# A decoder layer on eight cores: w_pe moved behind w_down, the last w_pg units waited for by halves, one output transfer for each piece

**Trace summary.** One profiled execution on the slowest core, in us unless ns is written; L12 is line 12 of the kernel. 1 busy time (PEld: TensorE's weight loads), 2 busy tenths in 40 slices (PEclk: granted clock), 3 DMA queues, 4 the chain that ended last, 5 costly groups with the idle time before them and its releaser, 6 DMA issues.

```text
span 290.2 us, 4494 instructions; the slowest of 8 cores (287.3 to 290.2 us)
## 1 busy us (share of the span) xinstructions
PE 268.2 (92%) x1743; PEld 204.5 (70%) x1743; DVE 170.9 (59%) x305; ACT 154.7 (53%) x259; POOL 71.1 (24%) x60
## 2 busy tenths in 40 slices
PE   0689999999999999999899999999999999999880
PEld 0468887998899998679889999654646466633350
DVE  0088281937677233387785718999997975400243
ACT  2594535354475014447667675988989693510110
POOL 0036000599998000910000000400430603100000
PEclk9959999999999999999999999999999999999996
DMA  6998945444533228699427799999999999999931
GB/s 160 305 302 231 288 144 146 147 150 145 148 104 105 83 90 189 164 272 253 151 81 245 239 291 343 300 348 285 327 312 293 296 365 309 321 316 340 326 106 36
DMA packets 45013, 65.70 MB, mean 226 GB/s; under 512 B 2019, under 2 KB 29291, under 8 KB 44991
## 3 DMA queue, kind: packets, MB, share of 16 engines
q1 hardware_dynamic: 43615, 63.39, 70.1%
q10 hardware_dynamic: 1376, 2.01, 3.4%
HBM read 65.11 MB, written 0.29 MB: 225 GB/s over the span
## 4 chain that ended last, share of the span: by engine, by line
PE 76%; DVE 7%; DMA 6%; ACT 5%; issue 3%; POOL 0%; ACTq 0%; SPq 0%; DVEq 0%
PE bank L793 51%; PE bank L945 7%; PE bank L893 5%; DMA raw_ring<-in_w_in 4%; DMA b_keys<-in_c_pad 3%; DVE w_lo L555 3%; PE bank L747 2%; PE bank L1057 2%; PE bank L689 2%; ACT w_hi L1107 2%; PE bank L735 1%; PE bank L924 1%; PE bank L702 1%; DVE values L1433 1%; PE bank L934 1%
## 5 line engine op out<-in xcount | busy, mean ns | idle before, releaser
L793 PE MATMUL bank<-w_hi,h_parts 128*128 128x256 f32 (+2 forms) x368 | 65.2, 279 | 0.0
L793 PE MATMUL bank<-h_parts,w_hi 128*128 128x512 f32 x160 | 52.4, 410 | 1.2 <-DVE h_parts L1597 1.2
L793 PEld LDWEIGHTS bank<-w_hi,h_parts 128*128 128x128 f32 (+1 forms) x368 | 52.5, 174 | 1.5 <-issue 0.2
L555 DVE TENSOR_TENSOR w_lo<-raw_ring,w_hi 128x2048 fp32r<-128x2048 f32 (+1 forms) x14 | 31.4, 2240 | 34.4 <-ACT w_hi L1107 21.1
L793 PE MATMUL bank<-w_lo,h_parts 128*128 128x256 f32 (+2 forms) x184 | 50.0, 274 | 0.0
L793 PEld LDWEIGHTS bank<-h_parts,w_hi 128*128 128x128 f32 x160 | 30.1, 195 | 7.5 <-DVE w_lo L555 1.4
L793 PE MATMUL bank<-h_parts,w_lo 128*128 128x512 f32 x80 | 32.3, 404 | 0.0
L793 PEld LDWEIGHTS bank<-w_lo,h_parts 128*128 128x128 f32 (+1 forms) x184 | 31.7, 172 | 0.0
L1797 POOL TENSOR_TENSOR act_t<-conv_y 128x128 f32<-128x128 f32 x11 | 14.7, 1340 | 51.7 <-DVE conv_y L1466 51.7
L1107 ACT ACTIVATE w_hi<-raw_ring 128x2048 fp32r<-128x2048 f32 x14 | 26.8, 1911 | 0.0
L1466 DVE SCALAR_TENSOR_TENSOR conv_y<-bank,conv_cols,conv_y 128x64 f32<-128x64 f32 x88 | 20.6, 278 | 8.9 <-ACT conv_y L1173 8.0
(11 more groups left out here) (244 smaller groups left out, 526.5 us busy)
## 6 DMA issues: line engine op xcount, KB each, us to landing
raw_ring<-in_w_in SPq DMA_DIRECT2D x10, 1024.0 KB, 6.9
raw_late<-in_w_up SPq DMA_DIRECT2D x6, 1024.0 KB, 10.6
raw_ring<-in_w_up SPq DMA_DIRECT2D x6, 1024.0 KB, 11.8
raw_more<-in_w_up SPq DMA_DIRECT2D x4, 1024.0 KB, 7.0
raw_ring<-in_w_in SPq DMA_DIRECT2D x6, 512.0 KB, 6.8
raw_ring<-in_w_out SPq DMA_DIRECT2D x3, 1024.0 KB, 5.5
raw_more<-in_w_down SPq DMA_DIRECT2D x3, 1024.0 KB, 13.0
raw_ring<-in_w_down SPq DMA_DIRECT2D x3, 1024.0 KB, 15.0
```

What stands on the lines that cost most here:

```text
L555: ins = eng.tensor_tensor(lo_of(u)[:, cols], raw_of(u)[:, cols], hi_of(u)[:, cols].bitcast(F32), ALU.subtract)
L793: mm = pe.matmul(dst, *((x, w) if weights_move else (w, x)), start=first and n == 0, stop=last and n == 2)
```

**Old kernel.**

| what | value |
|---|---|
| median of 3 runs | 291.16 us (290.94 to 292.05) |
| profiled execution, own time | 291.99 us |
| profiled execution, span of the slowest core (core 7) | 290.2 us |
| spans of all cores | 287.3 to 290.2 us |
| TensorE busy | 268.2 us, 92% of the span |
| DMA engines, the weights' queue | 63.39 MB, 70.1% |
| chain that ended last, on TensorE | 76% |

**Computes.**

```python
    u = causal_dwconv(h @ w_up[i], conv_w[i], conv_b[i])
    ug, uv = jnp.split(u, 2, axis=-1)
    x = x + (jax.nn.silu(ug) * uv) @ w_down[i]                 # w_down: 2816 x 1024
    gate = jax.nn.sigmoid(rms_norm(x, norm_ple[i]) @ w_pg[i])  # w_pg: 1024 x 1024
    x = x + gate * (p[i].astype(x.dtype) @ w_pe[i])            # w_pe: 256 x 1024
    return rms_norm(x, norm_final)
```

**Patch.** The w_pe unit is loaded and multiplied behind w_down, ahead of the transposes of y. The last transpose of the w_up results stands behind the first w_down unit. The banks of w_down and w_pe are exchanged. Each of the last two w_pg units signals by halves, two of its four transfers each, and TensorE waits for a half ahead of its products. A piece of the output is stored by one transfer for both halves of the partitions, where it was two.

```diff
-_unit("pe", 0, ("w_pe", 0, PLE // P, 0, D))
 DOWN = len(UNITS)
...
 for _k in range(0, FT, DOWN_ROWS):
     _unit("down", 0, ("w_down", _k, DOWN_ROWS, 0, D))
+PE_UNIT = len(UNITS)
+_unit("pe", 0, ("w_pe", 0, PLE // P, 0, D))
...
-        UP_TURNED, PE_BANK, SUM_BANK, DOWN_BANK, GATE_BANK, PLE_BANK = banks[4:8], banks[0], banks[1], banks[2], banks[4:6], banks[6:8]
+        UP_TURNED, PE_BANK, SUM_BANK, DOWN_BANK, GATE_BANK, PLE_BANK = banks[4:8], banks[2], banks[1], banks[0], banks[4:6], banks[6:8]
...
-        def out_piece(half, i):
-            return out[:, half * HALF + i * PIECE:half * HALF + (i + 1) * PIECE]
+        def out_piece(i):
+            return out.rearrange("t (h c) -> h t c", h=2)[:, :, piece_of(i)]
...
-                for matrix, k0, nk, c0, cols in UNITS[u][2]:
+                for n, (matrix, k0, nk, c0, cols) in enumerate(UNITS[u][2]):
+                    done = pg_in[2 * (u - PG - 2) + n // 2] if u >= PG + 2 else raw_full[raw_slot(u)]
...
-                      .then_inc(raw_full[raw_slot(u)], 16)
+                      .then_inc(done, 16)
...
-                if u == PE_UNIT:
+                if u == DOWN:
                     sp.wait_ge(mix_kept, 3)
...
             sp.wait_ge(finished, 1)
-            for half in range(2):
-                sp.dma_start(out_piece(half, 1), gain_row[rows_of(half), piece_of(1)]).then_inc(stored, 16)
-            sp.wait_ge(stored, 16 * 4)
+            sp.dma_start(out_piece(1), gain_row[:, piece_of(1)]).then_inc(stored, 16)
+            sp.wait_ge(stored, 16 * 2)
...
-            pe.wait_ge(up_ready, PRODUCTS - 2)
-            pe_products(PE_UNIT)
-            turn_up(CHUNKS - 1)
 
             def gate_products(u):
 
-                pe.wait_ge(raw_full[raw_slot(u)], raw_count(u))
+                last = u >= PG + 2
+                if not last:
+                    pe.wait_ge(raw_full[raw_slot(u)], raw_count(u))
...
                     for side in ((0, 1) if last else (u - PG,)):
+                        if last:
+                            pe.wait_ge(pg_in[2 * piece + side], 32)
                         for k in range(2):
...
-            pe.wait_ge(up_ready, PRODUCTS)
-            for u in range(DOWN, PG):
+            pe.wait_ge(up_ready, PRODUCTS - 3)
+            for u in range(DOWN, PE_UNIT):
                 pe.wait_ge(prod_ready, u - DOWN + 1)
                 down_products(u)
+                if u == DOWN:
+                    turn_up(CHUNKS - 1)
+            pe_products(PE_UNIT)
             turn_y(0)
             turn_y(1)
             gate_products(PG)
...
-            for half in range(2):
-                act.dma_start(out_piece(half, 0), gain_row[rows_of(half), 0:PIECE]).then_inc(stored, 16)
+            act.dma_start(out_piece(0), gain_row[:, piece_of(0)]).then_inc(stored, 16)
...
             def add_down(c):
 
                 dve.wait_ge(res_wide, 2)
-                dve.wait_ge(unit_done, PG)
+                dve.wait_ge(unit_done, PE_UNIT)
```

More of the change, by code:

```diff
@@ L92 @@
     _unit("up", 2 * WIDE + _v, ("w_up", 0, KT, _v * FF + 2 * WIDE * PAIR, PAIR))
-PE_UNIT = len(UNITS)
+UP_END = len(UNITS)
 PRODUCTS = 2 * WIDE + 2
@@ L151, in size_of @@
     return sum(nk * cols for _, _, nk, _, cols in UNITS[u][2])
-WHOLE = tuple(range(UP + 4, PE_UNIT - 2, 5)) + tuple(range(PE_UNIT, N_UNITS))
+WHOLE = tuple(range(UP + 4, UP_END - 2, 5)) + tuple(range(UP_END, N_UNITS))
 RAW, RAW_LATE, RAW_MORE, SPLIT = 3, 2, 2, 3
@@ L501, in build @@
                              "half_finished", "stored"))
+        pg_in = [sem(f"pg_in{i}") for i in range(4)]
         block = ctx.enter_context(nc.Block())
@@ L1032, in _ @@
             wait_taken(pe, UP - 1)
-            for u in range(UP, PE_UNIT):
+            for u in range(UP, UP_END):
                 if UNITS[u][1] >= 4:
@@ L1041, in _ @@
                     turn_up(m)
-            pe.wait_ge(up_ready, PRODUCTS - 2)
-            pe_products(PE_UNIT)
-            turn_up(CHUNKS - 1)
             def gate_products(u):
-                pe.wait_ge(raw_full[raw_slot(u)], raw_count(u))
+                last = u >= PG + 2
+                if not last:
+                    pe.wait_ge(raw_full[raw_slot(u)], raw_count(u))
                 w = raw_of(u).rearrange("p (k c) -> p k c", c=D)
-                last = u >= PG + 2
                 pe.wait_ge(ple_gained, 1 + last)
@@ L1338, in _ @@
             act.preload_act_table(ACT.Silu)
-            for u in range(UP + 2, PE_UNIT + 2):
+            for u in range(UP + 2, UP_END + 2):
                 for n in range(PRODUCTS):
```

**Estimate beforehand.** The prediction took TensorE and the load stream as both nearly full where the change acts. It summed 0.55 us from the new order and 0.5 us from the output to 1.05 us, so 290.1 us, range 289.2 to 291.1.

**Outcome.** Slower: a run takes 1.5% more time than it did.

The changed kernel takes 295.69 us (median of 4 runs, 295.35 to 295.76), the kernel before 291.46 us in the same measurement; the ratio is 1.0146, 95% interval 1.0127 to 1.0165. It is slower by about 4.3 us, where 1 us faster was forecast. Now and then an execution is slower because some cores run longer at a lower granted clock; the ratios of this document leave such executions out, the medians do not, and without the one in each of them the old stores in the changed kernel stand at 291.1 us and the stores of 4 x 32 rows at 293.6 us.

What follows compares the result with a forecast made beforehand.

Steps and rivals of the forecast that it cites:

- the output would gain 0.5 us: At the kernel's end, one output transfer per queue instead of two takes the second issue off: about 0.5 us.
- w_pe behind w_down hides the wait for VectorE's first add: Between w_down and the transposes of y, the add runs beside the w_pe products, closing the 0.57 us gap.
- the last w_pg unit was waited for once: At 279.95, a 0.28 us wait; its landing would soon bind, but half waits let the later products come 0.57 us earlier.
- strongest way to slower: Last w_pg half lands 3 us later, second sigmoid starts 1.7 us later, output gives 0.5 us back: 292.3 us.

**Why the prediction was wrong.**

The main cause of the 4.3 us: each pair of output stores became one transfer whose view of the output is 2 x 64 rows. With 2 outermost, only 2 of the 16 DMA engines carried it (2 small closing packets for each transfer, one from each engine that carries a part, where there were 16; mean busy share of the 16 engines 0.12 to 0.14), and from the start of the last scaling to the end of the kernel it took 9.06 to 9.33 us instead of 3.79 to 3.88 us. With these stores alone put into the old kernel it became 5.6 us slower (ratio 1.0193, 1.0162 to 1.0225); with the old stores back in the changed kernel it took 0.9982 of the old time (0.9961 to 1.0003). The loss of 5.3 us at the end, less the 0.66 us that the new order won, is 4.7 us of the profile, near the 4.3 us measured. A flat view of the same 128 rows, addresses and bytes, in permuted row order, gave 16 engines and 0.9948; a view of 4 x 32 rows gave 4 engines and 1.0052. So it is neither the size nor the number of transfers.

The Trainium skill, "DMA: Bandwidth & Descriptors", section "Why a DMA increments its semaphore by 16 and not by 1", states that a transfer looks at the slowest dimension of each side that isn't of size 1 and takes "the largest k ≤ 16 that divides both of those dim sizes". Here the sides are 128 partitions and an outermost 2, 4 or 128: by that rule 2, 4 and 16 engines, and the packet counts of the three traces agree.

Point by point:

- The prediction said that the output would gain 0.5 us, "if twice the rows in one transfer cost little more". This is the step that failed. The condition was the right one to name, but it was worded for the number of rows alone, with the new view of the output not looked at; the term was +5.3 us, not -0.5 us. That fewer transfers can save time holds: with the flat view two transfers end the kernel 0.85 us sooner than the old four (about 2.99 against 3.84 us from the last scaling). But that is not the second issue alone: on ScalarE's queue the two old issues took 1.29 us, the one of 2 x 64 rows 0.65 us, the flat one 0.38 us.
- It said that w_pe behind w_down hides the wait for VectorE's first add, 0.57 us. That held: from the start of the first products behind w_up to the last scaling, cores that wait for no load went from 35.72 to 35.06 us, 0.66 us less.
- It said that the last w_pg unit was waited for once, 0.28 us, would soon bind, and would be kept off the chain by the waits by halves. The 0.28 us is a pause of the weight loads on one core; TensorE's products ran on there without one (one group ends at 280.13 us, the next starts at 279.96 us). On two other cores of the kernel before, the same landing was on the chain. The rest held only in part: in the changed kernel's profile one core of eight has that landing on its chain, with the old stores back three have, and the slowest of these gave 0.4 of the 0.66 us back; with the flat view and with 4 x 32 rows it is four of eight. In the old order it was two of eight with the old stores and six of eight with the new ones. So in either order it differs much from one profiled execution to another. What the waits by halves are worth by themselves was not run and stays open, as does why the last landing came later in some executions.
- Its strongest way to slower was a late w_pg landing, at 292.3 us. The time ended on that side, but by the stores: in that case they still gave 0.5 us. The range, 289.2 to 291.1 us, held no case in which they cost.

**What to carry to other kernels.**

When two transfers are merged into one through a rearranged view, look first at which dimension comes outermost on either side: a small one there can undo all that the merging saves. Here the stores stood at the end of the kernel, where nothing runs beside them; what they would cost elsewhere was not run. Merge only if the outermost size keeps all sixteen engines, as 128 did here and 2 and 4 did not; else leave the transfers apart, as an issue cost 0.5 to 0.7 us here and two engines instead of sixteen cost 5.3 us. The flat view is open only where it names the same rows in the right order, which it does not in this kernel, so what stays is the changed kernel with the old four stores: 291.17 us against 291.76 us for the kernel before, with an interval that just includes no gain. And count the closing packets in the DMA view: in every run here they fit the number of engines that the busy share shows.

**What the runs showed of the hardware.**

- A row of 1 KB cost an engine 0.05 to 0.06 us when it was one of many in a store (from the ends at 128, 64 and 16 rows on an engine). At their best two engines moved 45 to 49 GB/s together, four 95 to 97 GB/s, and sixteen 184 to 225 GB/s with the four old transfers and up to 376 GB/s with the two flat ones.
- Two stores issued on two queues at once took turns on the same two engines: together they kept the mean busy share of the sixteen at 0.12 to 0.14, where 2 of 16 is 0.125.
- The view also changes the issue. The same 128 rows took 0.63 us to issue on SyncE's queue as 2 x 64, 0.67 us as 4 x 32, and 0.36 us flat; the old transfers of 64 rows took 0.52 to 0.58 us each. Why the flat one is cheaper was not tried.
- TensorE's clock can fall just ahead of the last products, those of the last norm. With 4 x 32 rows, on the slowest core, they took 1.01 us and not 0.61 us: the engine had been busy for 0.54 to 0.55 of each of three microseconds and had then waited 1.96 us, and the granted clock went from 1.00 to 0.50, from 2.4 to 1.2 GHz. In the kernel before one core had the same 0.4 us. What brings it was not tried.
